# Low weight parts of 55 chunks per layer formed by accumulating transfers onto a negated rounded chunk

**Profiler page.** How to read it: one execution, slowest core, us unless ns; L and a number is a source line. 1 busy time by engine, 2 the same in 40 slices (tenths; PEclk the granted TensorE clock), 3 DMA queues, 4 the chain that set the end, 5 groups by cost and what they waited for, 6 DMA issues and landing times.

```text
span 1815.9 us, 34638 instructions
## 1 busy us (share of the span) xinstructions
PE 1800.5 (99%) x14006; PEld 1742.0 (96%) x14006; DVE 1133.6 (62%) x1952; ACT 664.3 (37%) x1433; POOL 1189.2 (65%) x1396
## 2 busy tenths in 40 slices
PE   9999999999999999999999999999999999999999
PEld 8998889999999999999999988899999999999999
DVE  6676775332779579554656767752337895795554
ACT  4444553112535235323334444531134352352221
POOL 8685634656675875967676864346467759759584
PEclk9999999999999999999999999999999999999999
DMA  5242211324222222323342421122332223223232
GB/s 185 96 125 80 72 42 59 106 87 153 78 82 94 93 91 86 100 69 101 106 142 92 138 76 59 61 69 84 134 101 82 82 94 94 93 86 101 73 94 96
DMA packets 76239, 170.54 MB, mean 94 GB/s; under 512 B 6384, under 2 KB 34160, under 8 KB 76080
## 3 DMA queue, kind: packets, MB, share of 16 engines
q1 hardware_dynamic: 68752, 160.79, 27.7%
q10 hardware_dynamic: 7328, 7.54, 1.3%
HBM read 156.41 MB, written 9.79 MB: 92 GB/s over the span
## 4 chain that ended last, share of the span: by engine, by line
PE 88%; DVE 9%; ACT 2%; issue 1%; DMA 0%; POOL 0%; SPq 0%; DVEq 0%; ACTq 0%; POOLq 0%
PE ps L1958 59%; PE ps L2396 7%; PE ps L2011 4%; PE ps L2426 4%; PE ps L2139 3%; PE ps L2097 2%; DVE R L1342 1%; DVE xT L1701 1%; PE ps L2193 1%; PE ps L2050 1%; DVE mix L1697 1%; PE ps L2199 1%; DVE xn L1342 1%; PE ps L1998 1%; PE ps L2116 1%
## 5 line engine op out<-in xcount | busy, mean ns | idle before, releaser
L1958 PE MATMUL ps<-xn,wsp 128*128 128x272 f32 x7728 | 989.8, 289 | 3.1 <-DVE xn L1317 1.4
L1958 PEld LDWEIGHTS ps<-xn,wsp 128*128 128x128 f32 x7728 | 974.1, 189 | 7.7 <-issue 2.7
L760 POOL TENSOR_TENSOR wsp<-raw,wsp 128x256 fp32r<-128x256 f32 x656 | 514.3, 805 | 26.2
L755 POOL CAST wsp<-raw 128x512 fp32r<-128x512 f32 x328 | 223.4, 681 | 255.1 <-DMA raw<-in_wstream 198.0
L773 POOL TENSOR_TENSOR wsp<-raw,wsp 128x256 fp32r<-128x256 f32 (+1 forms) x174 | 212.5, 1243 | 6.6
L1958 PE MATMUL ps<-R,wsp 128*128 128x272 f32 x1632 | 209.4, 289 | 0.2 <-ACT RF L838 0.2
L766 POOL CAST wsp<-raw 128x1024 fp32r<-128x1024 f32 (+2 forms) x102 | 91.5, 907 | 178.4 <-DMA raw<-in_wstream 159.6
L1958 PEld LDWEIGHTS ps<-R,wsp 128*128 128x128 f32 x1632 | 206.0, 189 | 1.7 <-DVE xT L1371 0.5
L1342 DVE SCALAR_TENSOR_TENSOR R<-ps,R 128x512 fp32r<-128x512 f32 (+13 forms) x272 | 129.4, 499 | 65.7 <-ACT R L855 20.0
L748 POOL TENSOR_TENSOR wsp<-raw,wsp 128x512 fp32r<-128x512 f32 x64 | 94.4, 1496 | 68.0 <-DVE raw L1795 34.1
L1729 DVE SCALAR_TENSOR_TENSOR ps<-mix,vv,ps 128x546 f32<-128x546 f32 x88 | 69.5, 790 | 63.6 <-ACT ps L1177 63.6
(11 more groups left out here) (280 smaller groups left out, 2304.9 us busy)
## 6 DMA issues: line engine op xcount, KB each, us to landing
raw<-in_wstream SPq DMA_DIRECT2D x233, 512.0 KB, 3.6
raw<-in_wstream SPq DMA_DIRECT2D x48, 128.0 KB, 2.6
raw<-in_wstream SPq DMA_DIRECT2D x16, 384.0 KB, 3.2
raw<-in_kc SPq DMA_DIRECT2D x8, 512.0 KB, 3.5
raw<-in_vc SPq DMA_DIRECT2D x8, 512.0 KB, 4.3
xT<-in_x_in SPq DMA_DIRECT2D x8, 272.0 KB, 5.9
out_k_out<-mix ACTq DMA_DIRECT2D x8, 272.0 KB, 3.0
xT<-in_x_in SPq DMA_DIRECT2D x1, 2176.0 KB, 9.1
```

The lines of the kernel that those rows point to most:

```text
L755: nc.gpsimd.tensor_copy(dst[:, 0, f], part[:, f]).then_inc(S["w_hi"], 1)
L760: ins = nc.gpsimd.tensor_tensor(dst[:, 1, f], part[:, f], dst[:, 0, f].bitcast(F32), ALU.subtract)
L1958: mm = pe.matmul(z[:, h], w[:, x, (k0 + k) * P:(k0 + k + 1) * P], rhs[:, y, k, h * HT:(h + 1) * HT], start=(k == 0 and (x, y) == (0, 0)), ...
```

**Old kernel.**

| | us |
|---|---|
| median of 3 runs | 1817.53 |
| profiled execution, its span | 1815.9 |
| TensorE (PE) busy | 1800.5 (99%) |
| VectorE (DVE) busy | 1133.6 (62%) |
| ScalarE (ACT) busy | 664.3 (37%) |
| GpSimd (POOL) busy | 1189.2 (65%) |
| longest total of TensorE's waits for GpSimd in the list of waits | 1.1 |
| HBM read, written | 156.41 MB, 9.79 MB |

**Task.**

```python
y_a = o_sb.reshape(B, T, SB_W) @ w_proj_sb
y_b = o_mla.reshape(B, T, MLA_OW) @ w_proj_mla
mix = (jax.nn.sigmoid(gate_a) * y_a + jax.nn.sigmoid(gate_b) * y_b) @ w_out
x = x + rmsnorm(mix, g_post_mix)
u = rmsnorm(x, g_pre_ffn) @ w_up
u_ext = jnp.concatenate([conv_past, u], axis=1)
uc = conv_b
for i in range(CONV_W):
    uc = uc + u_ext[:, i:i + T] * conv_w[i]
gate, val = uc[..., :D_FF], uc[..., D_FF:]
f = (jax.nn.gelu(gate, approximate=True) * val) @ w_down
```

**Change tried.** For 55 chunks of each layer (`SUMMED`: the mixing from the third projection chunk on, the output projection, and those up-projection chunks whose third predecessor in the stream is also one of the up projection), GpSimd's cast and subtraction are gone. ScalarE writes the high part and the negated high part (two copies of 128 x 1024) after its work on the tile of the chunk three places earlier. GpSimd then issues a DMA that reads the chunk from HBM a second time and adds it onto the negated part in `wsp`, and TensorE waits for that DMA's semaphore. The load into `raw` stays. Several semaphores of the two layers are merged into one with a count, and `eps_made` into `made`; this changes no order.

```diff
+UP = ("upg", "upv")
+SUMMED = STREAM[ST_AT[("proj", 2)]:ST_AT[("out", KT - 1)] + 1]
+SUMMED += [c for n, c in enumerate(STREAM) if c[0] in UP and STREAM[n - 3][0] in UP]
+HALVED = [c for c in FINE if c[0] not in ("ukuv", "K", "V", "CT", "CR", "CC", "pp", "down") and c not in SUMMED]
...
+        SPLIT_AFTER = {last_tile(STREAM[ST_AT[c] - 3]): c for c in SUMMED}
...
+            lo_in = [st.enter_context(nc.semaphore(f"lo_in{i}")) for i in range(SLOTS)]
...
                         part = raw[:, n_raw % SLOTS, 1, 0:w]
+                        if ch in SUMMED:
+                            pool.wait_ge(pre["negated"], len(SUMMED) * layer + SUMMED.index(ch) + 1)
+                            pool.dma_start(dst[:, 1], wstream[layer, CHUNK_AT[ch]], accum_op=ALU.add).then_inc(lo_in[n_raw % SLOTS], 16)
+                            continue
...
+                    def negated(c):
+
+                        slot = ring_slot(layer, c)
+                        act.wait_ge(raw_in[slot], 16 * LOADS[layer * NST + ST_AT[c]])
+                        ac(wsp[:, slot, 0], raw[:, slot, 1], ACT.Copy)
+                        ac(wsp[:, slot, 1], raw[:, slot, 1], ACT.Copy, scale=-1.0).then_inc(pre["negated"], 1)
...
                         elif n in ("ga", "gb"):
                             gate((n, j))
+                        if (n, j) in SPLIT_AFTER:
+                            negated(SPLIT_AFTER[(n, j)])
...
                         ac(halves(fT[:, j]), z, ACT.Copy).then_inc(S["act_read"], 1)
+                        if ("out", j) in SPLIT_AFTER:
+                            negated(SPLIT_AFTER[("out", j)])
...
                            bias=vv[:, V_CB + f:V_CB + f + 1]).then_inc(S["conv0"], 1)
+                        if t in SPLIT_AFTER:
+                            negated(SPLIT_AFTER[t])
...
                     def split(chunk, k, first):
 
-                        if chunk in HALVED:
+                        if chunk in SUMMED:
+                            if first:
+                                slot = ring_slot(layer, chunk)
+                                pe.wait_ge(lo_in[slot], 16 * SUMS_IN[layer * NST + ST_AT[chunk]])
+                        elif chunk in HALVED:
```

More of the change, by code:

```diff
@@ L77 @@
 FINE = [c for n, c in enumerate(STREAM) if n <= ST_AT[("proj", 1)] or n > ST_AT[("pp", 0)]]
-HALVED = [c for c in FINE if c[0] not in ("ukuv", "K", "V", "CT", "CR", "CC", "pp", "down")]
 LOADS = [sum(KT // 2 if STREAM[m % NST][0] in ("v", "pp") else 1 for m in range(n % SLOTS, n + 1, SLOTS))
          for n in range(DEPTH * NST)]
+UP = ("upg", "upv")
+SUMMED = STREAM[ST_AT[("proj", 2)]:ST_AT[("out", KT - 1)] + 1]
+SUMMED += [c for n, c in enumerate(STREAM) if c[0] in UP and STREAM[n - 3][0] in UP]
+HALVED = [c for c in FINE if c[0] not in ("ukuv", "K", "V", "CT", "CR", "CC", "pp", "down") and c not in SUMMED]
+SUMS_IN = [sum(STREAM[m % NST] in SUMMED for m in range(n % SLOTS, n + 1, SLOTS)) for n in range(DEPTH * NST)]
 def ring_slot(layer, c):
@@ L91, in lows @@
 def lows(c):
-    return sum((len(DOWN_LOWS) if m[2] >= NP else 0) if m[0] == "down" and m[1] < LAST else 1 for m in STREAM[:ST_AT[c] + 1])
+    return sum((len(DOWN_LOWS) if m[2] >= NP else 0) if m[0] == "down" and m[1] < LAST else m not in SUMMED for m in STREAM[:ST_AT[c] + 1])
 def chunk_floats(c):
@@ L595, in build @@
                  "ones_set cache_used "
-                 "x_st x_back c_hi c_lo c_st rope_done rope_hi rope_lo kr_st "
+                 "c_hi c_lo c_st rope_done rope_hi rope_lo kr_st "
                  "m_neg e_done p_scaled sig "
                  "mi_raw mi_hi mi_lo conv0 tail_done conv2 gelu_done g_raw g_hi g_lo "
-                 "p_in p_hi p_lo conv_st").split()
+                 "p_hi p_lo").split()
         with ExitStack() as st:
             pre = {n: st.enter_context(nc.semaphore(n)) for n in
-                   ("con_in", "late_in", *(f"x_in{k}" for k in range(KT)), "c_in", "y_done0", "y_gate0", "y_raw0", "qr_in", "made", "eps_made", "squares", "added", "summed", "logs", "roots", "sum_raw", "sum_hi",
+                   ("con_in", "late_in", *(f"x_in{k}" for k in range(KT)), "c_in", "y_done0", "y_gate0", "y_raw0", "qr_in", "made", "negated", "x_st", "x_back", "p_in", "conv_st", "squares", "added", "summed", "logs", "roots", "sum_raw", "sum_hi",
                     "y_st")}
@@ L679, in _ @@
                     if layer > 0:
-                        sp_.wait_ge(S["x_st"], 16)
-                    sp_.dma_start(xT[:], x_dram if layer > 0 else x_in.rearrange("(k p) t -> p k t", p=P)).then_inc(S["x_back"], 16)
-                    sp_.dma_start(mix[:, 0:2, 0:T], p_in[layer].rearrange("(k p) t -> p k t", p=P)).then_inc(S["p_in"], 16)
+                        sp_.wait_ge(pre["x_st"], 16)
+                    sp_.dma_start(xT[:], x_dram if layer > 0 else x_in.rearrange("(k p) t -> p k t", p=P)).then_inc(pre["x_back"], 16)
+                    sp_.dma_start(mix[:, 0:2, 0:T], p_in[layer].rearrange("(k p) t -> p k t", p=P)).then_inc(pre["p_in"], 16)
                     load_to(ST_AT[("down", LAST, 2)])
                     sp_.wait_ge(S["tail_done"], 2 * FT)
-                    sp_.dma_start(conv_out[layer], ctail[:]).then_inc(S["conv_st"], 16)
+                    sp_.dma_start(conv_out[layer], ctail[:]).then_inc(pre["conv_st"], 16)
                     if layer < DEPTH - 1:
@@ L692, in _ @@
                     load_to(NST)
-                    sp_.wait_ge(S["conv_st"], 16)
+                    sp_.wait_ge(pre["conv_st"], 16 * (layer + 1))
                     if layer == DEPTH - 1:
@@ L787, in _ @@
                     nc.scalar.activation(start_sq[k], xT[:, k], ACT.Square).then_inc(pre["squares"], 1)
-                act.wait_ge(pre["eps_made"], 1)
+                act.wait_ge(pre["made"], 1)
                 act.wait_ge(pre["summed"], 1)
@@ L1061, in _ @@
                     if layer > 0:
-                        act.dma_start(x_dram, xT[:]).then_inc(S["x_st"], 16)
+                        act.dma_start(x_dram, xT[:]).then_inc(pre["x_st"], 16)
                     c_tile()
@@ L1074, in _ @@
                     if layer > 0:
-                        act.wait_ge(S["x_st"], 16)
+                        act.wait_ge(pre["x_st"], 16)
                     else:
@@ L1138, in _ @@
                         ac(halves(fT[:, j]), z, ACT.Copy).then_inc(S["act_read"], 1)
+                        if ("out", j) in SPLIT_AFTER:
+                            negated(SPLIT_AFTER[("out", j)])
                         if j in (4, 5):
-                            act.wait_ge(S["p_in"], 16)
+                            act.wait_ge(pre["p_in"], 16 * (layer + 1))
                             ac(p_s[:, 0, j - 4], mix[:, j - 4, 0:T], ACT.Copy).then_inc(S["p_hi"], 1)
@@ L1312, in _ @@
                 nc.vector.memset(rstd[:], 0.0)
-                nc.vector.memset(epsb[:], EPS).then_inc(pre["eps_made"], 1)
+                nc.vector.memset(epsb[:], EPS).then_inc(pre["made"], 1)
                 dve.wait_ge(SS[0]["vec_in"], 16)
@@ L1599, in _ @@
                     if layer > 0:
-                        dve.wait_ge(S["x_st"], 16)
+                        dve.wait_ge(pre["x_st"], 16)
                     v_tile(("v", 0))
@@ L1691, in residual @@
                         dve.wait_ge(S["rstd_done"], which)
-                        dve.wait_ge(S["x_back"], 16)
+                        dve.wait_ge(pre["x_back"], 16 * (layer + 1))
                         dve.wait_ge(S["act_read" if last[0] == "out" else "dve_read"], (aread if last[0] == "out" else dread)(last))
@@ L1912, in _ @@
             def _(pe):
-                pe.wait_ge(pre["eps_made"], 1)
+                pe.wait_ge(pre["made"], 1)
                 for k in range(KT):
@@ L2278, in _ @@
                     if layer == 0:
-                        pe.wait_ge(pre["made"], 2)
+                        pe.wait_ge(pre["made"], 3)
                     for s in range(STEPS):
```

**Estimate beforehand.** TensorE, busy 1800.5 of 1815.9 us, was taken as the bound: at most a few us come back, and the new chain fits with nothing to 4 us to spare. Forecast 1819 us, 8 times in 10 between 1812 and 1855.

**After the run.** The kernel now needs 3.5% more time.

The changed kernel took 1881.9 us (median of 4 runs, 1880.76 to 1883.13) against 1817.47 us before: a ratio of 1.0353 with a 95% interval of 1.0338 to 1.0368. It is 64.4 us slower.

A forecast was written before the change was run, and what follows sets the result against it.

The forecast's parts named there:

- nothing to gain: Casts and subtractions taken off GpSimd shorten nothing that sets the end; TensorE's longest waits for GpSimd are 1.1 us in all.
- the few us that the prediction allowed: At most a few us of small idle times can come back, through a VectorE with less company.
- the terms of the steady chain: Up projection: 12.0 us less 1.9 us ScalarE's end, 2.3 us copies, leaves 7.8 us; issue and transfer take 4 to 7.5.
- ScalarE's room: ScalarE, busy 10.68 of 50 us, has room for some 19 us of copies per 50.
- VectorE's slack: ScalarE's added delay falls into waits of VectorE; a PSUM bank pair has a whole tile's time to be read.
- that is the time from the end of the tile three chunks earlier to the first matmul that needs the sum: Two up-projection tiles, 654.70 - 642.67 = 12.0 us, were taken as the time available for copies, issue and transfer.
- The landing time: A plain 512 KB load lands 3.6 us after issue; an accumulating one also reads its destination, so 4 to 7.5 us.
- The way to slower: Issue and landing take 9 us: three-chunk chains run 1.2 us over, 110 chunks cost 44 us; slower by over 0.2%: 0.40.

**Why the prediction was wrong.**

**Main cause.** The change makes each low part wait for a chain in series: the chunk's own load, two ScalarE copies (2 x 1.04 us), GpSimd's issue and a second 512 KB transfer that lands a median 5.5 us later. It needs about 10 us from the end of the tile three chunks earlier. Where the schedule gives less, TensorE waits: 51.4 us in 17 waits, and its clock is then granted below full speed; together the profiled span grew by 63.1 us. A kernel with the same ScalarE copies but a GpSimd subtraction in place of the second transfer took 1842.15 us, and with the first three summed up chunks also given back to GpSimd 1821.02, against 1817.9 before and 1881.9 with the change.

**Right: nothing to gain.** The prediction argued that taking casts and subtractions off GpSimd shortens nothing, as TensorE never waits for it. GpSimd lost 350 us of busy time and VectorE 58; TensorE's waits for GpSimd, 1.1 us in all, went away, which is within the few us that the prediction allowed.

**Right: the terms of the steady chain.** The copies were put at 2.3 us at most and measured 2.09; issue and landing at 4 to 7.5 us and measured 5.5 in the median, though up to 9.4; ScalarE's room and VectorE's slack were enough. In 8 consecutive up tiles on summed weights, behind three that GpSimd had split, TensorE ran without a gap (11 tiles in 66.31 us).

**The step that failed: "that is the time from the end of the tile three chunks earlier to the first matmul that needs the sum", 12.0 us, read from one steady pair of up tiles and applied to all 110 chunks.** Three chunks earlier is a distance in the stream and not in time. The first three up tiles are interleaved and end together, so the fourth has no notice at all: 8.25 us of wait. The copies for the sixth stand in ScalarE's program behind work that hangs on the fourth tile, and cost another 6.87. With the change undone for only three chunks a layer there, the kernel took 1849.32 us: undoing 6 of 110 sums gave back half of the loss. The diff's key "after the last tile of the third predecessor", together with the interleaved loop, was enough to see it.

**A term left out: other traffic.** The landing time was taken from plain loads as if the transfers had the engines to themselves. At the start of the output projection 2.8 MB of x and p are reloaded; there one sum took 9.4 us to land, the longest of all, and the next chunk's own load came so late that its sum started at 422.66. TensorE waited 6.05 us in the first layer's stretch. With that reload moved behind three more chunk loads, and all else as changed, the kernel took 1874.44 us: 7.5 us came back, and waits moved to later chunks.

**The way to slower was priced by the wrong form.** The prediction had 1862 us if every chain ran over by a little. The measured 1881.9 came from a few chains with long overruns. If the loss of 64.4 us were spread evenly, 0.59 us a sum, the kernel with those 6 sums undone would have given back 3.5 us; it gave back 32.6.

**A second-order cost not priced: the clock.** After the 8.25 us gap the next two tiles took 14.16 us in place of 12.0, with a granted clock of 0.86 in the stretch: part of it ran at 1.2 in place of 2.4 GHz. In the first layer the waits sum to 25.4 of a loss of 32.05 us; the lower clock in the stretches behind the gaps (0.86 also from 428 to 450 us, behind the waits in the output projection) accounts for most of the difference.

What stays open: with five sums a layer undone (the three up chunks and two of the output projection) the kernel still took 1838.71 us, with twelve waits of up to 2.0 us for sums. That they come from the second transfer is supported by the kernel of 1821.02 us, which forms 104 low parts behind the same ScalarE copies with a GpSimd subtraction: there TensorE waits once for one of them, 0.4 us. How much of each wait is the transfer's length, and how much the later landing of the plain loads (4.4 in place of 3.6 us), was not separated.

**What to carry to other kernels.**

A lookahead of so many chunks is worth the time between the two events at each place of the program: check it where tiles are interleaved, where a new stage starts, and where a large transfer is in flight, and not only in the steady loop. Work placed on another engine takes a place in that engine's program order, and so waits for all that stands ahead of it; one late tile can delay the preparation of a later one. Relieving an engine that the bottleneck never waits for brings next to nothing, and the new path must be short enough at its worst place.

**What the runs showed of the hardware.**

- The accumulating transfers took twice the DMA engines' time for each byte: 57.68 MB held 18.8% of 16 engines' span (0.326% per MB), the plain queue's 160.79 MB 25.8% (0.160% per MB), a factor of 2.03. The Trainium skill, page "Collectives: The Full Stack", section "The bandwidth ceiling: the fold count and why AG ≠ RS ≠ AR", puts the halved rate of a ReduceScatter against an AllGather down to the add's two source reads and not to the add itself. The factor of this trace agrees with a halved rate, for a local sum in place of a collective; no run here tells the reads from the add, from the rounding to fp32r or from the other queue (software_dynamic) that these transfers use.
- The sums slowed the plain loads beside them: 512 KB landed after 4.4 us with them, after 3.6 in the kernel before, and after 3.6 again with a GpSimd subtraction in place of the second transfer. The Trainium skill, page "DMA: Bandwidth & Descriptors", section "Issuing engines are not separate DMA queues", says that transfers of all issuing engines share the same 16 DMA engines and interleave. The landing times agree.
- Issuing one such transfer kept GpSimd busy for 0.87 us, less than the subtraction that it replaced (2.4 us in one piece of 128 x 1024, four pieces of 0.8 us where it was cut in quarters); GpSimd's time was not what counted.
- GpSimd's subtractions lengthened VectorE's instructions beside them. In the kernel before, one addition of 128 x 544 took 0.72 us with GpSimd idle and the next of its kind 2.42 us beside a subtraction of 128 x 1024. A group of 64 VectorE instructions of 128 x 272 took a mean 744 ns before, 506 with the change, and 822 with one whole subtraction for each chunk in place of the second transfer. That is a part of the 58 us that VectorE lost; it did not shorten the kernel.
- ScalarE copies 128 x 1024 from SBUF to SBUF in 1.04 us; a kernel with 104 pairs of them beside the rest of ScalarE's work, and a GpSimd subtraction behind each pair, took 3.1 us longer than the kernel before.
